# Three gate modulation tiles moved from the middle of the second stage to its last dozen tiles

**Trace summary.** The page is one execution under the profiler, slowest core; times in us unless marked ns, Lnnn a source line. Parts: engine busy times, 40 slices in busy tenths (PEclk is TensorE's granted clock), DMA queues, the critical chain, the costliest instruction groups (busy, mean ns, idle before and its releaser), DMA issues.

```text
span 481.8 us, 4277 instructions; the slowest of 8 cores (479.1 to 481.8 us)
## 1 busy us (share of the span) xinstructions
PE 400.0 (83%) x1651; PEld 265.5 (55%) x1651; DVE 328.3 (68%) x322; ACT 186.3 (39%) x198; POOL 5.2 (1%) x26
## 2 busy tenths in 40 slices
PE   1984886497597678989799799987899999999994
PEld 1932332132233223677577588765678777777682
DVE  0355265526625461596999898688877799998885
ACT  1510020000000001865657555445566767666402
POOL 4000000000000000000000000000000000000000
PEclk9997898979889797999999989998999999999998
DMA  8999999999999999999999999999999999999982
GB/s 216 330 339 342 348 346 339 350 343 344 337 340 336 348 347 348 341 345 350 345 344 339 337 348 343 344 326 340 341 352 341 347 343 344 346 346 341 341 280 87
DMA packets 13423, 159.80 MB, mean 332 GB/s; under 512 B 1494, under 2 KB 1622, under 8 KB 2780
## 3 DMA queue, kind: packets, MB, share of 16 engines
q1 hardware_dynamic: 12816, 157.03, 94.9%
q10 hardware_dynamic: 588, 2.51, 1.5%
HBM read 158.49 MB, written 1.05 MB: 331 GB/s over the span
## 4 chain that ended last, share of the span: by engine, by line
DMA 52%; PE 23%; DVE 16%; ACT 4%; issue 3%; SPq 0%; DVEq 0%
DMA raw<-w_stream 51%; DVE lo L618 7%; PE ps L914 7%; DVE raw L595 4%; ACT hi L437 4%; PE ps L865 3%; PE ps L926 3%; PE ps L1090 3%; DMA columns_sb<-cols 2%; PE ps L860 2%; PE ps L861 2%; PE ps L877 1%; PE ps L916 1%; DVE arena L672 1%; PE ps L919 1%
## 5 line engine op out<-in xcount | busy, mean ns | idle before, releaser
L618 DVE TENSOR_TENSOR lo<-raw,hi 128x2048 fp32r<-128x2048 f32 x72 | 163.7, 2287 | 49.1 <-ACT hi L437 49.0
L437 ACT CAST hi<-raw 128x2048 fp32r<-128x2048 f32 x72 | 135.2, 1907 | 95.0 <-DMA raw<-w_stream 93.0
L595 DVE CUSTOM_DVE_ANT_0 raw<-raw,c,columns_sb 128x2048 f32<-128x2048 f32 x47 | 110.3, 2348 | 82.3 <-DMA raw<-w_stream 76.1
L914 PE MATMUL ps<-raw,x_in 128*128 128x512 f32 x128 | 75.2, 742 | 45.2 <-DVE x_in L635 24.8
L860 PE MATMUL ps<-hi,u_own 128*128 128x512 f32 x224 | 92.3, 412 | 9.7 <-ACT hi L437 9.4
L861 PE MATMUL ps<-hi,u_own 128*128 128x512 f32 x224 | 89.3, 399 | 0.0
L914 PEld LDWEIGHTS ps<-raw,x_in 128*128 128x128 f32 x128 | 28.9, 238 | 85.4 <-issue 60.5
L865 PE MATMUL ps<-lo,u_own 128*128 128x512 f32 x224 | 62.8, 402 | 7.9 <-DVE lo L618 7.7
L860 PEld LDWEIGHTS ps<-hi,u_own 128*128 128x128 f32 x224 | 43.0, 192 | 24.0 <-issue 9.9
L458 ACT CAST u_own<-x_in 128x128 fp32r<-128x128 f32 x16 | 4.8, 298 | 128.1 <-DVE x_in L635 128.1
L865 PEld LDWEIGHTS ps<-lo,u_own 128*128 128x128 f32 x224 | 40.5, 189 | 24.2 <-DVE lo L618 16.6
(11 more groups left out here) (127 smaller groups left out, 269.9 us busy)
## 6 DMA issues: line engine op xcount, KB each, us to landing
raw<-w_stream SPq DMA_DIRECT2D x66, 2048.0 KB, 15.8
raw<-w_stream SPq DMA_DIRECT2D x14, 1024.0 KB, 14.7
x_in<-xt ACTq DMA_DIRECT2D x2, 1024.0 KB, 17.7
raw<-w_stream SPq DMA_DIRECT2D x3, 512.0 KB, 7.1
arena<-w_grp SPq DMA_DIRECT2D x1, 1024.0 KB, 15.1
out<-z SPq DMA_DIRECT2D x3, 256.0 KB, 2.1
raw<-w_stream SPq DMA_DIRECT2D x2, 256.0 KB, 6.9
out<-z ACTq DMA_DIRECT2D x1, 256.0 KB, 2.6
```

Of the source, the lines that this page charges most:

```text
L437: nc.scalar.copy(hi[:, m % HI], raw[:, slot(("w", m))]).then_inc(w_hi, 1)
L595: nc.vector.tensor_tensor_reduce(out=tile, in0=tile, in1=c2[:], scale=0.5, scalar=bias[:, n:n + 1], op0=ALU.mult, op1=ALU.add, accum_out=m ...
L618: nc.vector.tensor_tensor(lo[:, s], raw[:, s], hi[:, m % HI].bitcast(F32), ALU.subtract).then_inc(w_lo, 1)
L914: nc.tensor.matmul(ps[:, bank], u_full[:, k, T:], raw[:, s, n * NB:(n + 1) * NB], start=k == 0, stop=k == NK - 1)
```

**Timings so far.**

- time, median of 3 runs: 485.42 us (484.2 to 494.69)
- time of the profiled execution, and its span: 483.54 us, 481.8 us
- spans of the 8 cores: 479.1 to 481.8 us
- busy: TensorE, VectorE, ScalarE: 400.0, 328.3, 186.3 us
- moved by DMA: 159.80 MB, mean 332 GB/s
- queue of the weight stream: 94.9% of 16 DMA engines over the span

**Reference program.**

```python
mod = silu(c) @ w_ada + b_ada                  # w_ada: 2048 x 6144
shift, scale, gate = split(mod, 3)
u = x * (1 + scale) + shift
h = u @ w_in                                   # 2048 x 7680
p_in, p_gate, q, k, v, a_gate, g_merge = split(h)
y_pool = pool_mixer(p_in, w_pool_grp, pool_scale) * silu(p_gate)
y_attn = sliding_window_attention(q, k, v, sinks) * silu(a_gate)
g_pool, g_attn = split(sigmoid(g_merge), 2)
merged = g_pool * (y_pool @ w_pool_up) + g_attn * (y_attn @ w_attn_up)
out = merged @ w_out
return layernorm(ALPHA * x + gate * out, ln_g, ln_b)
```

**Modification.** Behind the second stage's tiles 29, 31 and 34 no gate tile stands any more, the one behind tile 27 stands behind 28, and gate tiles stand behind tiles 64, 67 and 70 instead. Counted from one, these are the 65th, 68th and 71st tile. The host lays out the stream in the same order, and VectorE reduces the tiles where they stand. The third gate row is spread ahead of tile 72 and copied behind tile 74, where it was 44 and 46. The number of tiles, bytes and instructions is the same.

```diff
-GATE_AFTER = (5, 10, 13, 15, 17, 19, 21, 23, 25, 27, 29, 31, 34)
+GATE_AFTER = (5, 10, 13, 15, 17, 19, 21, 23, 25, 28, 64, 67, 70)
...
-AT_GATE = (38, 41, 44)
+AT_GATE = (38, 41, 72)
 AT_Z = (68, 70)
```

**Forecast.** The weight stream was taken to bound the kernel where gate tiles leave, so only the tail could move: 0.6 us earlier against 0.9 us of spread, +0.3 us, perhaps given back by pauses. Forecast: no difference, 485.4 us, range 483.4 to 487.6 us.

**After the run.** Run time went up by 0.71%.

| | before | changed |
|---|---|---|
| median of 8 runs | 484.40 us | 487.49 us |
| ratio, with its 95% interval | 1 | 1.0071 (1.0055 to 1.0088) |
| profiled execution, and its span | 483.54, 481.8 us | 488.61, 486.9 us |
| spans of the 8 cores in it | 479.1 to 481.8 us | 479.5 to 486.9 us |

The change costs 3.1 us of the medians. One of the eight runs before and two of the changed kernel fell in a slower state of the chip, at 494 us and more: the medians count them, the ratio leaves them out. The page of the changed kernel, slowest core (core 3), begins as follows; the row PEclk is the granted TensorE clock in tenths.

A forecast was written before the change was run, and what follows sets the result against it.

The forecast's parts named there:

- Where the gate tiles are taken out, the stream bounds the kernel and the ring absorbs the denser stretch: Middle of the second stage: weight stream bounds, TensorE waits for data, denser stretch is absorbed, stream ends when it did.
- VectorE starts the last rest 0.6 us earlier: Ahead of tile 71's rest, VectorE does a 2.35 us gate reduction replacing 2.28 plus 0.68 us: about 0.6 us earlier.
- The spread adds 0.9 us on TensorE's path: Third gate row's eight matmuls, ahead of tile 72: at most 1.2 us, by overlap about 0.9 us more.
- The pauses of TensorE may give back as much: Near the end: pauses may cancel the +0.3 us sum, as the last spread also waits for the unmoved last gate tile.
- The strongest way to a slower end: TensorE pauses at new gate tiles, its clock falls before the 12.25 us block: 1.7 us lost, 487.1 us; slower chance 0.02.

The follow-up runs named there:

- the repeat: The changed kernel run once more without alteration, on another chip: 486.36 us against 483.69 us before, ratio 1.0062 (1.0035 to 1.0090).

**Why the prediction was wrong.**

The forecast was no difference, 485.4 us; the kernel got 3.1 us slower (487.49 against 484.40 us, ratio 1.0071). That 487.49 us still lies in the stated range, 483.4 to 487.6 us, is luck: the range was laid around the 485.42 us of three runs, and eight runs of the same kernel have a median 1.0 us lower.

**The main cause** is the place of the third gate row's spread (eight small matmuls of TensorE that copy four gate columns over the partitions), directly ahead of the last whole tiles (the four that are multiplied without `hi` and `lo`), together with the clock that TensorE had there. With the spread moved from tile 72 to tile 70 and nothing else altered, the changed kernel takes 1.0011 times the time of before (0.9987 to 1.0035). The cause has two parts, told apart by matmuls added to TensorE's pauses (its waits while VectorE is at a gate tile near the end), with which the granted clock stayed at 1.00:

- The spread's own work on the path: with the pauses filled, the kernel is at 1.0022 with the spread ahead of 72 and at 1.0003 with it ahead of 70, a difference of 0.93 us of the medians; the trace has 0.89 us for the eight matmuls.
- The lower clock: without the added matmuls the changed kernel is at 1.0071 and, on another chip, 1.0062, which is 0.4 to 0.5% or about 2 us above 1.0022. In the mean of all cores it is 1.5 to 1.7 us (482.6 and 482.8 against 481.1 us), and more on the slowest core. In the first pair of profiles the stretch from the rest of tile 71 (its `lo`, the last that VectorE forms) to the first LayerNorm matmul grew by 2.72 us in the mean of the cores; less 0.89 for the spread, 1.8 us are left for the clock. About 0.5 us of the 2 lies ahead of this stretch, in a later start of the rest: see the second step below.

Step by step:

- *Where the gate tiles are taken out, the stream bounds the kernel and the ring absorbs the denser stretch.* Right as a rule: with the three gate tiles away from the middle but also away from the end (behind 50, 53 and 56) the kernel is at 1.0007 of before. It misses a part. In these profiles a pair of cores often runs at 0.81 of the clock through the middle. Before, the two such cores were back above it between 300 and 320 us; in the two profiled executions of the changed kernel four of six such cores stayed there until 340 us or later, and on the slowest one the DMA engines then lost 3.8 us over 40. That lengthens single slow cores of the changed kernel and not the typical one: the mean start of the rest of tile 71 moved by 0.04 us in the first pair of profiles.
- *VectorE starts the last rest 0.6 us earlier.* The saving was there and did not reach the path. From the arrival at ScalarE of the pair of tiles that brings tile 70 (before, of the pair in the same places) to the start of the rest of tile 71, seven of eight cores take 7.67 us, where all took 8.21. But that pair came 0.55 us later (mean of 8 cores, 445.12 against 444.57 us), and the start moved by +0.04 us. In the two kernels with the spread ahead of tile 70, the pauses filled or not, the pair came at 444.49 us, and the rest began at 452.17 and 452.16 us, 0.6 us earlier than the 452.78 of before, as forecast. With the pauses filled and the spread ahead of 72 it came at 444.66 us. What delayed it in the changed kernel (445.12 and, in the repeat, 445.18 us) was not isolated.
- *The spread adds 0.9 us on TensorE's path.* Right, at the full clock. In the changed kernel it took 1.70 us on the slowest core.
- *The pauses of TensorE may give back as much.* This step failed. TensorE could not run ahead, since the last lo products wait for VectorE; a pause only gave it idle time (2.64 us instead of 0.43 on the slowest core), and behind it the granted clock was 0.54 to 0.60 for 3 us on four of the eight cores. The reason given for it, that the last spread also waits for the last gate tile, was not so either: before, the last gate column was ready 1.3 us ahead of its spread, which came directly behind TensorE's own work, so a delay of TensorE was passed on in full.

```profile
469.58 0.08 DVE L608 DVE_READ_ACCUMULATOR2_ANT mod<- 128x1 f32 x1
...
470.97 0.61 PE L877 MATMUL ps<-ident,mod 128*128 128x128 f32 x4
```

- *The strongest way to a slower end*: the clock falls at the new gate tiles, ahead of the whole tiles, for 1.7 us. This was the measured outcome, about 1.8 us in the mean of the cores, and it stood as the exception where it was the rule: in two profiled executions of the changed kernel 12 of 16 cores had a mean clock below 1.00 between 454 and 460 us. It should have been in the sum. It missed a second kind of low clock, a steady 0.81 towards the end. In the first profile the whole tiles take 12.84 and 12.65 us up to the next spread on cores 5 and 6, which had only the fall behind the pause, and 13.68, 13.94 and 13.37 us on cores 0, 2 and 3, which had both; at the full clock it is 12.09. On two cores of the repeat, at 0.81 all through them, it is 14.71 us. The slowest core of each of these two profiles was one at 0.81 at its end.

The Trainium skill, page "TensorE: Matmul & The Clock Gate", section "What's actually happening", says that the array's clock is throttled by default, that activity releases it, and that an idle array drops to 1.2 GHz. The trace agrees so far: the low values stand right behind pauses, 0.54 after three microseconds with 1.08 us of work, and with all three pauses filled every core is granted 1.00 from 420 to 470 us. Not every such pause was followed by one, though.

**What stays open.** The pauses alone cost little or nothing: with the spread ahead of tile 70 and the pauses unfilled, the mean span of all cores is 480.3 us, as with the pauses filled; the slowest core is at 482.4 against 481.8 us. Two cores busy for 1.03 and 1.08 us of three were then granted 1.00 and 0.54. Why the place of the spread goes with the clock is not shown. In the slower kernel the small matmuls of the spread follow the last lo products, in the faster one the whole tiles do. That alone does not decide it: core 7 of the changed kernel waited 2.55 us, did the spread, and kept the clock at 1.00 through it and the whole tiles,

```profile
453.38 1.19 PE L865 MATMUL ps<-lo,u_own 128*128 128x512 f32 x4 [2.55 <-DVE lo L618]
454.41 1.05 PE L877 MATMUL ps<-ident,mod 128*128 128x128 f32 x8
455.30 12.25 PE L1090 MATMUL ps<-raw,arena 128*128 128x256 f32 x56
```

and one core of the faster kernel fell to a mean of 0.72 between 454 and 460 us without a spread in that place. The waits differ too: 1.71 to 2.71 us on 15 of 16 cores of the changed kernel's two profiles, and at most 2.33 us, on five of eight cores below 1.6, where the spread was ahead of tile 70. That shorter waits kept the clock was not tested either. The steady 0.81 at the very end, from 469 us or earlier, appears in the profiles of the changed kernel and of the one with only its last pause filled (12 of 24 cores), and on no core of the other five; what brings it on there was not isolated. Nor was a core at 0.81 in the middle brought about on purpose, so the price of the missing gate tiles on such a core rests on comparing cores.

**What to carry to other kernels.**

Work that waits for a late input should be placed in a pause of its engine, not directly ahead of the block that sets the end: two tiles earlier the same eight matmuls were free within the measurement, in front of the block they cost 0.9 us and, with the clock, about 3. Here an engine gained nothing from less work, as its next input came from another engine; it only paused, and a pause of TensorE shortly before the end must be priced with the clock behind it. When a stream bounds all cores alike, look also at the core with the lowest clock: in the repeat of the changed kernel the stream lost 3.8 us on such a core, and the slowest core is the metric. And compare two pages only after looking at which core each shows: 415.9 and 400.0 us of busy TensorE stand side by side in the same execution of the kernel before.

**What was not expected of the hardware.**

- Adding 32 matmuls (some 7.3 us of work, as eight took 1.82 us from 452.21 to 454.03) to a kernel made it faster, from 1.0071 and 1.0062 to 1.0022 of before, mostly by the clock, which was 1.00 on all cores from 420 to 470 us.
- TensorE ran at a steady 0.81 on two cores of a die (cores 4 and 5 before, 2 and 3 in the changed kernel) for over 100 us, while the other two of the same die stood at 1.00 but for short falls. The Trainium skill, page "TensorE: Matmul & The Clock Gate", section "Seeing it yourself", tells of a peak-current limiter at 13/16 of the clock, 81.2%, that takes the whole die once three of its cores run dense matmuls. The level agrees; that it takes the whole die does not hold in the middle of these runs, and the measurement decides. At the end of the changed kernel's first profile it did: cores 0 to 3 all stood at 0.81 from 469 to 471 us. In the repeat it did on cores 4 to 7 from 467 us on, while of the other die cores 2 and 3 stood at 0.81 and cores 0 and 1 at 1.00.
- Such a clock cost nothing while the stream had gate tiles in it: cores 4 and 5 of before ended at 479.1 and 481.0 us, within the range of the others, as the windows of its core 4 show:

```profile
280.00:300.00 20.00, 20.00 (x103) 17.58 (x102) 16.79 (x11) 8.98 (x7) 0.00 (x0) 0.81 1.00 345
300.00:320.00 20.00, 20.00 (x84) 16.73 (x84) 16.51 (x13) 8.98 (x7) 0.00 (x0) 0.91 1.00 342
320.00:340.00 20.00, 15.89 (x68) 12.04 (x66) 15.05 (x11) 9.64 (x8) 0.00 (x0) 0.91 0.99 336
```
